# An encoder block on eight cores: eight staging pieces for the last three FF1 tiles, and another form of the last FF2 tile

### Which function is being tuned?

```python
proj = x @ w_in                                  # q | k | v | gu | gv
attn = banded_window_attention(q, k, v, sink)    # |t-s| <= 128, 128-blocks
sgu  = chunked_spatial_gating(gelu(gu), gelu(gv), ...)
mix  = concat(rms_norm(attn), rms_norm(sgu)) @ w_out
x    = layer_norm(ALPHA * x + mix, ln1_g, ln1_b)
h    = square(relu(x @ w_ff1))                   # FF1: 8192x1024 @ 1024x4096
x    = layer_norm(ALPHA * x + h @ w_ff2, ln2_g, ln2_b)   # FF2: 4096 -> 1024
```

### What was edited?

For the last three FF1 tiles the two staging buffers are replaced by a ring of eight, cut from the memory of the hidden tile `hT[1]`; one VectorE operation (a memset that waits for the earlier users of that memory) stands ahead of them. In all tiles the two halves of a piece are tracked as buffers of their own, so the two squarings no longer wait for each other, and VectorE's squaring has a longer planned duration (680 elements for 512). The last FF2 tile has a function of its own: its matmuls go row half by row half and column half by column half, each column half is combined and counted as soon as it is done, and the apply is two VectorE passes per column half, (y - mean) * g and then * rstd + b, each followed by a 256 KB store. The waits of an operation are taken in the order of the recording.

```diff
-                for d in o.deps:
+                for d in sorted(o.deps, key=lambda d: d.idx):
...
+    NHXT = 3
...
+    hst2 = [[Buf(h_.ap[:, k * 512:(k + 1) * 512], f"hh{i}_{k}") for k in range(2)] for i, h_ in enumerate(hst)]
+    A.cover([b_.lt for h2 in hst2 for b_ in h2])
...
-    hT[1] = [over(f"hT1_{g}", BF16, [16, 256]) for g in range(2)]
+    hT[1] = []
+    hx, hx2 = [], []
+    for g in range(2):
+        ap = A2.alloc(BF16, [16, 256])
+        t = Buf(ap, f"hT1_{g}", extra=A.under(*A2.last))
+        hxgate_w = t.extra
+        flat = ap.rearrange("p a b -> p (a b)")
+        for k in range(4):
+            hx.append(Buf(flat[:, k * 1024:(k + 1) * 1024], f"hx{g}{k}"))
+            hx2.append([Buf(hx[-1].ap[:, z * 512:(z + 1) * 512], f"hx{g}{k}{z}") for z in range(2)])
+            t.extra = t.extra + [b_.lt for b_ in hx2[-1]]
+        hT[1].append(t)
+        hxw.extend(hxgate_w)
...
+        if i == NI - NHXT:
+            R.dve(lambda e: e.memset(nmr1[0].ap, 0.0), [], [hxg, nmr1[0]] + hxw, 1)
         for g in range(8):
-            hs = hst[hn[0] % 2]
-            hkey = f"hst{hn[0] % 2}"
+            if i >= NI - NHXT:
+                j = hn[0] % len(hx)
+                hs, h2, hkey, hg = hx[j], hx2[j], f"hx{j}", [hxg]
+            else:
+                j = hn[0] % 2
+                hs, h2, hkey, hg = hst[j], hst2[j], f"hst{j}", []
...
-                eng(lambda e, hs=hs, r_=r_, k=k: e.tensor_tensor(out=hs.ap[:, k * 512:(k + 1) * 512], in0=r_.ap, in1=r_.ap,
-                                                                 op=ALU.mult), [r_], [hs], 512)
+                eng(lambda e, hk=h2[k], r_=r_: e.tensor_tensor(out=hk.ap, in0=r_.ap, in1=r_.ap, op=ALU.mult),
+                    [r_] + hg, [h2[k]], 512 if k else 680)
             R.dma("sp", lambda e, hs=hs, g=g: e.dma_start(out=hsc[i, :, g * 1024:(g + 1) * 1024], in_=hs.ap),
-                  [hs], [h_lt[i][g]], hkey, 262144)
+                  h2, [h_lt[i][g]], hkey, 262144)
...
-            aff = R.dve if i == NI - 1 else R.pool
+            aff = R.pool
...
+    def ff2_last(i):
+
+        R.tag = f"ff2{i}"
+        R.at(1000.0 + i, 1.0, 50)
+        hb, yo = hT[i % NHT], x1r[i % 3]
+        ps = psY[i % 2]
+        for s_ in range(2):
+            p = s_
+            yh = [Buf(yo.ap[:, s_, hf * 512:(hf + 1) * 512], f"yh{s_}{hf}", extra=[yo.lt] if s_ == 0 and hf == 0 else []) for hf in range(2)]
+            for hf in range(2):
+                sl = slice(hf * 512, (hf + 1) * 512)
+                for q in range(8):
+                    R.pe(lambda e, s_=s_, q=q, hf=hf: [e.matmul(ps[s_][hf].ap, lhsT=hb[fc // 16].ap[:, fc % 16, s_ * 128:(s_ + 1) * 128],
+                                                                rhs=w2c[fc // 4].ap[:, fc % 4, hf * 512:(hf + 1) * 512],
+                                                                start=(fc == 0), stop=(fc == 31)) for fc in range(q * 4, q * 4 + 4)],
+                         [hb[q // 4], w2c[q]], [ps[s_][hf]], [512] * 4)
+                R.dve(lambda e, s_=s_, hf=hf, y_=yh[hf]: e.scalar_tensor_tensor(
+                    out=y_.ap, in0=ps[s_][hf].ap, scalar=1.0 / ALPHA, in1=y_.ap, op0=ALU.mult, op1=ALU.add),
+                    [ps[s_][hf], yh[hf], yo], [yh[hf]], 512)
+                R.dve(lambda e, hf=hf, p=p, y_=yh[hf]: e.bn_stats(out=stB[p].ap[:, hf * 6:(hf + 1) * 6], in_=y_.ap), [yh[hf]], [stB[p]], 512)
+            R.dve(lambda e, p=p: e.bn_aggr(out=mvB[p].ap, in_=stB[p].ap), [stB[p]], [mvB[p]], 52)
+            rsqrt(mvB[p].ap[:, 1:2], mvB[p], epsB, 1.0, lnvB[p], rstdB[p])
+            for hf in range(2):
+                R.dve(lambda e, hf=hf, p=p, y_=yh[hf]: e.scalar_tensor_tensor(
+                    out=y_.ap, in0=y_.ap, scalar=mvB[p].ap[:, 0:1], in1=G2.ap[:, hf * 512:(hf + 1) * 512],
+                    op0=ALU.subtract, op1=ALU.mult), [yh[hf], mvB[p], G2], [yh[hf]], 512)
+            for hf in range(2):
+                R.dve(lambda e, hf=hf, p=p, y_=yh[hf]: e.scalar_tensor_tensor(
+                    out=y_.ap, in0=y_.ap, scalar=rstdB[p].ap, in1=B2.ap[:, hf * 512:(hf + 1) * 512],
+                    op0=ALU.mult, op1=ALU.add), [yh[hf], rstdB[p], B2], [yh[hf]], 512)
+                R.dma("sp" if hf == 0 else "act", lambda e, s_=s_, hf=hf, y_=yh[hf]: e.dma_start(
+                    out=out[i * 256 + s_ * 128:i * 256 + (s_ + 1) * 128, hf * 512:(hf + 1) * 512], in_=y_.ap),
+                    [yh[hf]], [], f"outl{s_}{hf}", 262144)
...
-        ff2(i)
+        if i < NI - 1:
+            ff2(i)
+        else:
+            ff2_last(i)
```

More of the change, by code:

```diff
@@ L490, in over @@
         return Buf(ap, name, extra=A.under(*A2.last))
+    hxw = []
+    hxg = LT("hxg")
     w2c = [over(f"w2c{q}", BF16, [4, D]) for q in range(8)]
```

### What does the profiler show before the change?

How to read it: one execution, slowest core, us unless ns; L and a number is a source line. 1 busy time by engine, 2 the same in 40 slices (tenths; PEclk the granted TensorE clock), 3 DMA queues, 4 the chain that set the end, 5 groups by cost and what they waited for, 6 DMA issues and landing times.

```text
span 2826.8 us, 57933 instructions; the slowest of 8 cores (2812.3 to 2826.8 us)
## 1 busy us (share of the span) xinstructions
PE 2653.2 (94%) x20844; PEld 1731.2 (61%) x20844; DVE 1277.8 (45%) x2430; ACT 1311.5 (46%) x2561; POOL 951.2 (34%) x663
## 2 busy tenths in 40 slices
PE   4689999999999999999999998899999999999996
PEld 2357777777777777777777676675444444444442
DVE  5665565556556556555555563112222221232222
ACT  4566666767667667766766663221111110111111
POOL 0333333333333333333433334222333322333322
PEclk8799999999999999999999999899999999999998
DMA  9744333334333333333324326554444344444331
GB/s 258 231 119 105 88 94 98 98 84 109 95 85 104 104 90 98 98 98 91 103 84 115 80 91 158 134 157 134 158 149 142 141 151 152 173 157 141 141 113 75
DMA packets 110139, 345.86 MB, mean 122 GB/s; under 512 B 11680, under 2 KB 11680, under 8 KB 99744
## 3 DMA queue, kind: packets, MB, share of 16 engines
q1 hardware_dynamic: 72208, 199.27, 20.7%
q10 hardware_dynamic: 17920, 100.67, 10.6%
q0 software_dynamic: 19728, 42.21, 9.7%
HBM read 250.10 MB, written 134.22 MB: 136 GB/s over the span
## 4 chain that ended last, share of the span: by engine, by line
PE 76%; ACT 6%; DMA 5%; issue 5%; DVE 4%; POOL 3%; ACTq 0%; SPq 0%; DVEq 0%; POOLq 0%
PE psum L818 25%; PE psum L850 24%; PE psum L772 8%; PE psum L663 4%; PE psum L681 4%; PE psum L679 4%; DMA hsc<-arena 2%; PE psum L730 2%; POOL arena L870 1%; PE psum L738 1%; POOL arena L872 1%; DMA out<-arena 1%; ACT L684 1%; DMA arena<-w_gu 1%; PE psum L671 1%
## 5 line engine op out<-in xcount | busy, mean ns | idle before, releaser
L818 PE MATMUL psum<-arena 128*128 128x256 bf16 x8192 | 1000.8, 274 | 45.5 <-ACT arena L821 26.6
L850 PE MATMUL psum<-arena 128*128 128x512 bf16 x4096 | 892.1, 379 | 12.2 <-DVE arena L857 8.9
L818 PEld LDWEIGHTS psum<-arena 128*128 128x128 bf16 x8192 | 782.9, 98 | 194.2 <-issue 67.9
L850 PEld LDWEIGHTS psum<-arena 128*128 128x128 bf16 x4096 | 399.6, 98 | 498.0 <-issue 24.6
L823 POOL TENSOR_TENSOR arena<-arena 128x512 bf16<-128x512 f32 x256 | 268.1, 1047 | 603.4 <-ACT arena L821 263.6
L788 POOL TENSOR_TENSOR arena<-arena 128x1024 f32<-128x1024 f32 x128 | 306.6, 2395 | 460.9 <-ACT arena L785 454.9
L821 ACT ACTIVATE arena<-psum 128x512 f32<-128x512 f32 x512 | 302.4, 594 | 330.6 <-PE psum L818 291.5
L650 ACT ACTIVATE arena<-arena 128x1 f32<-128x1 f32 x320 | 91.8, 290 | 771.6 <-DVE arena L863 644.3
L733 DVE SCALAR_TENSOR_TENSOR arena<-psum,arena 128x512 f32<-128x512 f32 x380 | 255.9, 685 | 227.5 <-PE psum L730 174.5
L857 DVE SCALAR_TENSOR_TENSOR arena<-psum,arena 128x512 f32<-128x512 f32 x128 | 88.5, 692 | 589.0 <-PE psum L850 511.0
L870 POOL TENSOR_TENSOR arena<-arena 128x1024 f32<-128x1024 f32 x62 | 145.6, 2349 | 563.1 <-ACT arena L867 563.1
(11 more groups left out here) (85 smaller groups left out, 2217.0 us busy)
## 6 DMA issues: line engine op xcount, KB each, us to landing
hsc<-arena SPq DMA_DIRECT2D x256, 256.0 KB, 2.5
arena<-hsc ACTq DMA_DIRECT2D x64, 1024.0 KB, 5.6
arena<-x SPq DMA_DIRECT2D x64, 512.0 KB, 4.8
x1s<-arena SPq DMA_DIRECT2D x64, 512.0 KB, 3.3
arena<-x1s ACTq DMA_DIRECT2D x32, 1024.0 KB, 5.8
out<-arena SPq DMA_DIRECT2D x32, 1024.0 KB, 5.0
arena<-xt POOLq DMA_DIRECT2D x64, 256.0 KB, 5.0
arena<-w_ff SPq DMA_DIRECT2D x32, 512.0 KB, 5.7
```

Of the source, the lines that this page charges most:

```text
L818: R.pe(lambda e, fc=fc, ph=ph, z=z: [e.matmul(ph.ap[:, z * 256:(z + 1) * 256], lhsT=w1q[fc // 4].ap[:, c, (fc % 4) * 128:(fc % 4 + 1) * 12 ...
L850: R.pe(lambda e, s_=s_, q=q: [e.matmul(ps[s_][hf].ap, lhsT=hb[fc // 16].ap[:, fc % 16, s_ * 128:(s_ + 1) * 128], rhs=w2c[fc // 4].ap[:, fc ...
```

### What were the times without the change?

| | us |
|---|---|
| time, median of 3 runs | 2823.64 (2820.36 to 2826.41) |
| the profiled execution: its time | 2828.33 |
| its span, slowest core (3) | 2826.8 |
| spans of all cores | 2812.3 to 2826.8 |
| TensorE busy | 2653.2 (94%) |
| VectorE busy | 1277.8 (45%) |
| ScalarE busy | 1311.5 (46%) |
| GpSimd busy | 951.2 (34%) |
| idle before FF1's matmuls (L818) | 45.5 |
| idle before FF2's matmuls (L850) | 12.2 |
| 256 KB store to hsc, issue to landing, median | 2.5 |
| 1 MB store to out, issue to landing, median | 5.0 |

### What happened to the run time?

Faster: a run takes 0.53% less time than it did.

| | before | after |
|---|---|---|
| median of the runs beside each other, us | 2825.18 | 2808.82 |
| ratio of after to before, 95% interval | | 0.9947 (0.9932 to 0.9963) |
| profiled execution: slowest core, us | 2826.8 | 2804.5 |
| profiled execution: mean of the eight cores, us | 2818.8 | 2796.4 |
| idle before FF1's matmuls (slowest core), us | 45.5 | 38.7 |

The change makes the kernel about 15 us faster, and on a second chip 0.9936 (0.9915 to 0.9957). Executions in which the cores of one die fell to a lower clock for long are left out of the ratios and of all means over executions. The time lies inside the predicted range, but only about half of the forecast came (28 us by its sum, 29 to 30 by the two medians before).

The account below looks back on a forecast made before the run. TensorE was taken to carry the kernel (94% of the span). Up to 19 us from FF1 stops and 12 us at the end sum to -31 us; with 3 us given back, it predicted 2795 us, range 2781 to 2810.

Parts of the forecast that it names:

- The sum by rows: At the kernel's end: row half draining under matmuls, 6 us for VectorE's last chain, 2.5 us for a store; removes 12 us.
- Eight pieces hold about 28 us of FF1 work, more than those waits, so up to 19 us go.: Last three FF1 tiles: eight staging pieces outlast VectorE's waits for stores, removing TensorE's stops and slow matmuls, up to 19 us.
- both long stops of TensorE: Last three FF1 tiles: TensorE stands 8.34 and 6.02 us because of the staging pieces; slow matmuls cost 2.4 + 2.4 us more.
- The 6.02 us stop: Last three FF1 tiles: TensorE's later stop, said to arise in the same way as the 8.34 us one.
- The 3 us "given back" at FF2's start: FF2's start may wait for transfers: late weight requests, and second tile's hidden load waiting for the ring's stores; 3 us lost.
- the danger: First 1740 us: planned duration reorders every engine's stream; if 45.5 us idle before FF1 matmuls doubled, about 2838 us; slower 0.04.
- halves as worth nothing: Earlier FF1 tiles: separate halves of a piece may save little; nothing was counted.

### Why was the prediction half right?

- **The main cause of the measured 15 us is the last tile.** With the last tile alone the kernel took 0.9935 (0.9915 to 0.9955) of the time before, no more than with the whole change (0.9947, and 0.9936 on the same chip). The time from TensorE's last matmul to the end fell from 20.5 to 8.7 us; 12 us were predicted. The sum by rows held: the first row half drained under the second's matmuls, VectorE's chain behind the last matmul took 5.5 us where 6 were estimated, and the store 3.2 us where 2.5 were.
- **The step that failed: "Eight pieces hold about 28 us of FF1 work, more than those waits, so up to 19 us go."** The prediction took both long stops of TensorE (8.34 and 6.02 us, with 4.8 us of slow matmuls behind them) to lie in the last three tiles. Counted back from FF1's last eviction, 48 evictions are three tiles, and they begin at 1811 us; the 8.34 us stop ended at 1771 us, in tile 27, where the two old pieces are still used. FF1 had been taken to end at 1840 to 1860 us, where FF2's first matmuls appear; its last one starts at 1934 us. That takes 8.34 + 2.4 = 10.7 us out of the sum. After the change there is still a 5.61 us stop of the same kind in tile 28. With the ring widened to five tiles the loss in tiles 27 and 28 fell from about 12 to 4.0 us: the mechanism was right and the place was wrong.
- **The 6.02 us stop was credited to the ring too, and the ring did not earn it.** With the ring taken out of the changed kernel the time was 0.9906 (0.9890 to 0.9922), not above the changed kernel's 0.9936 (0.9915 to 0.9957), and tiles 29 to 31 lost 4.4 us instead of 5.3 to 5.5. The fall from 9.2 us in the kernel before comes with the new order of the streams: with the planned duration and the last tile alone it is 5.0 us, with halves and last tile alone 9.5. The stop was also read from core 3 alone, where it was a wait for a piece (VectorE's squaring waited 11.29 us for a store). On cores 1, 2, 4, 5 and 6 of the kernel before, the stop at this place (3.62 to 5.87 us) stands ahead of FF2's first matmuls and ends with the reload of the first hidden tile, which does not pass through the ring; a squaring waited for a store beside it (9.45 us on core 5). With the ring out of the changed kernel no stop at this place was over 2.47 us. Core 5's row:

```profile
1827.81 3.57 PE L850 MATMUL psum<-arena 128*128 128x512 bf16 x8 [3.62 <-DMA arena<-hsc]
```

- **The 3 us "given back" at FF2's start were right in size by luck.** FF2 did not wait for its tile; the reload behind the ring sat in ScalarE's stream and held two evictions of FF1's last tile for 4.79 us, which cost TensorE 2.61 us and slow matmuls after it.
- **The longer planned duration was named as the danger, and halves as worth nothing.** The danger did not come: TensorE's idle time before FF1's matmuls fell from 45.5 to 38.7 us, though the front as a whole lost 169.0 us instead of 165.0. In one trace each, the planned duration with the last tile saves 7 us in tiles 27 and 28, 4 in tiles 29 to 31 and 4 in FF2 against the last tile alone, and costs 3 in the front, nearly all of it on one core; the halves in the old order save about 1 us. The means of the cores over all executions say otherwise: each against the kernel before on its own chip, they fell by 17 us with the last tile alone (3 executions), by 22 with the halves added to it (8) and by 24 with the planned duration added (7). The times are 0.9915 (0.9890 to 0.9941) with the halves and 0.9935 (0.9903 to 0.9968) with the planned duration. How much of the time each carries stays open. So does why the new order shortens the waits for stores. A candidate is when the first two blocks of FF2 weights are asked for: on core 3, 1747.1 us before and 1757.9 us with the planned duration, and VectorE's longest wait for a store there ends 22.3 and 14.5 us later (1769.46 and 1772.40 us); it was not tried.
- **One profiled execution is not the time.** From the profile before to the one after, the mean of the cores falls by 22 us (2818.8 to 2796.4) and so does the slowest core (2826.8 to 2804.5), where the timed ratio says 15. The profile before was slower than the times beside it and the profile after the fastest of its five, so sums over these two traces promise more than the times hold.

### What carries over to other kernels?

Before a stop is credited to a change that acts on some tiles only, find the stop's tile: count evictions or stores back from the last one, not from where the next stage's first matmuls appear, since the stages overlap. Look at the stop on every core, too: what ends it can differ. Undo each part alone: here the part with the longest reasoning, the ring, was worth nothing, and the last tile, with a sum of a few durations, nearly everything. Compare means over several executions before a difference between two traces is believed. A buffer that borrows the memory of a later load delays that load's issue, and if an engine that still has work issues it, that work waits too; and where a list scheduler fixes the streams, a planned duration is a change to the whole program.

### What did the runs show of the hardware?

A stop of a few microseconds can cost more than its idle time: after 10.17 us of idling, 64 matmuls of 256 columns took 9.68 us, and after 8.34 us, 88 took 12.75 us, where 160 took 18.80 us undisturbed. The granted clock was 0.74 of full between 1760 and 1780 us in the kernel before, around the 8.34 us stop, and 1.00 in the next 20 us. The stop's length alone does not decide it: in the kernel after, on core 5, 32 matmuls behind a stop of 2.40 us took 3.65 us, no more than undisturbed ones (3.66 us, from 1777.74 us on), with a granted clock of 1.00, while 64 behind a stop of 2.61 us took 8.94 us, with a granted clock of 0.83 between 1907 and 1916 us.
